# Three units of the second MLP in places of their own; VectorE adds the squares, sums ahead of last groups, adaLN tiles singly, last unit by halves

## The chip, the cores and the metric

The kernel runs on all 8 cores of one Trainium2 chip. Each core computes 128 of the 1024 tokens, and nothing is exchanged between cores. The metric is the device time in microseconds (us) of the slowest core, as the median of several runs.

## What is computed

The reference is one sample through two layers and a final norm, in fp32. Cut to what matters here:

```python
def modulate(x, g, shift, scale):
    return rmsnorm(x, g) * (1 + scale) + shift
h, hc = x, ctx                                   # 1024 latent tokens, 256 context tokens, width 1024
for i in range(2):
    sh1, sc1, g1, sh2, sc2, g2 = split(silu(c) @ ada_w[i] + ada_b[i], 6)     # adaLN, ada_w 1024 x 6144
    if i == 0:                                   # states of the context first, then the latent tokens
        h = h + g1 * hybrid_mixer(modulate(h, norm_mix_g[0], sh1, sc1), ...)
    else:
        h = h + g1 * conformer_conv(modulate(h, norm_mix_g[1], sh1, sc1), ...)
    h = h + g2 * square(relu(modulate(h, norm_mlp_g[i], sh2, sc2) @ mlp_w1[i])) @ mlp_w2[i]
return rmsnorm(h, final_norm_g)
```

`hybrid_mixer` is one input projection (z, x, B, C, dt, u, v), a short convolution with silu, a bidirectional state-space scan over chunks of 128 tokens, a spatial gate, and an output projection. `conformer_conv` is a projection with a sigmoid gate, a depthwise convolution of 31 taps, a layer norm, silu and a projection.

## The kernel before

Activations stand with channels on the 128 partitions: 8 tiles of channels by 1350 columns at first (the core's own window, seven other chunks and two of context), later the 158 columns of a window (128 tokens and 15 on each side), in the last MLP 128.

Each engine runs its own hand-written list in program order, and semaphores join them. TensorE (PE) multiplies, in this order: sums of squares of the first norm (`SQ_SUMS`, L527), adaLN columns of the first norm (`ada_products`, L507, and `ada_turn`, L516) between the dt and B projections (L540, L544), C and B (L560), eight x units in high and low parts (`project_parts`, L574 to L576) with the scan of earlier heads between them (`turn_x`, L585 and L621; `scan`, L633 to L645), v (L688), z and gu (`gate`, L705), s (L727), out (L740), the norms (`h_sums`, L747), the first MLP (`mlp`, L761 and L772), pw1 (L834), a part of the convolution (L841), pw2 (L862), the second MLP in three products of high and low parts (`mlp_in_parts`, L791 and L804), turning (L812), and the last norm.

Weights come as 113 units of 128 x 2048 fp32 (1 MB; an x unit is half of one) over SyncE's queue (SP, L449 and L451). `SLOT` tells where a unit lies: 4 places in `ring`, and 2 more at the end of `big` once that is free. SP issues units in order; ahead of each it waits until the unit that had the place is used up (`PREV`, L440 and L442). In between it issues x, `few` (all small parameters and the triangles, 974 KB), `w_b` (1 MB) and others.

The other 80 adaLN tiles (128 x 1024, 512 KB) come over GpSimd's queue (POOL, L481), each issued when VectorE has used the tile that had its buffer: 2 buffers until `ADA_SMALL` tiles, 5 from then on. VectorE (DVE) reduces one with a single instruction (`ada_tile`, L1234). `modulations(n)` puts n of them at a place of its list: in x unit m `MODS_X[m]` of them, then 4 in the z stage, 8 in the out stage, 21 in `squares`, and 2 ahead of each of 7 groups of the first MLP's second product; `ada_bias` and `scale_gain` (L1571 to L1575) stand ahead of the last group's addition.

At a norm of h, DVE adds a group to h (`add_to_h`, L1547), ScalarE (ACT) squares it (L1143), PE sums the eight tiles over partitions (L747), ACT makes the reciprocal root (L1114, L1116), DVE multiplies (L1553), ACT adds the shift (L1150). In the x stage ACT rounds a unit's weights to the high part (`x_weights_high`, L1016), and DVE makes the low part (`x_weights_low`, L1432), for which `project_parts` waits:

```python
                if 1 <= m < KT - 1:
                    x_weights_low(m + 1)
...
                convolve(4 + m)
...
                if m >= 1:
                    weigh_tiles(m - 1)
                scan_product(m)
```

`weigh_tiles` (L1397, L1402) reads the PSUM banks that `turn_x` fills, and both `scan` and the next `turn_x` wait for it (`xw_ready`). At the end ACT and DVE each copy half of the last product (L1223, L1663), PE turns it in 8 tiles, DVE adds, the last norm follows, DVE writes 8 tiles of the output (L1668), and SP stores each (L467).

## Time and profile before

| | |
|---|---|
| median of 3 runs | 759.32 us (758.68 to 760.98) |
| profiled execution, its own time | 764.98 us |
| span of its slowest core, core 3 | 763.2 us |
| spans of the other cores | 749.3 to 761.7 us |
| PE busy | 699.3 us, 92% |
| DVE, ACT, POOL busy | 465.0, 342.1, 56.4 us |
| HBM traffic of the core | 169.93 MB read, mean 223 GB/s |

The profile is one execution, of the slowest core unless another is named. A span runs from the core's first to its last instruction; the time of an execution has 1.8 us more around it. Starts are us from the span's start. "PEclk" is the TensorE clock that the throttle granted: 1.00 is 2.4 GHz, 0.50 is 1.2 GHz. An fp32 matmul has two records.

### The profile page before, as it was taken

To read this page: it belongs to the slowest core of one execution; us is meant where nothing else is said; L and a number is where in the kernel's file an instruction comes from. 1 tells how busy PE (TensorE), PEld (TensorE's weight loads), DVE (VectorE), ACT (ScalarE), POOL (GpSimd) and SP (SyncE) were. 2 spreads that over 40 slices of the span, in tenths; PEclk is the share of its full clock that TensorE was granted. 3 is DMA by queue.
4 is the path that set the end of the run, shared out by engine and by line. 5 is a ranking of instruction groups with operands and counts; after the bars stand their busy time and mean duration, and the time that the engine had idled before them with its cause. 6 is when DMAs were issued, how large, how long until landed. Compare 5 with 4: busy or idle time off the path is not lost.

```text
span 763.2 us, 12465 instructions; the slowest of 8 cores (749.3 to 763.2 us)
## 1 busy us (share of the span) xinstructions
PE 699.3 (92%) x4389; PEld 621.4 (81%) x4389; DVE 465.0 (61%) x839; ACT 342.1 (45%) x591; POOL 56.4 (7%) x92
## 2 busy tenths in 40 slices
PE   1799999899999989989998999899969988999996
PEld 0345579788889879979998999899959977788884
DVE  1253889878999786426434453332236984588884
ACT  4545665665566567114202111391021016578762
POOL 0000000111111000010010111111000000022000
PEclk9989999899999989999999999999989997999999
DMA  8994011656564554399899999999976601999960
GB/s 242 336 307 126 28 17 48 176 151 162 154 158 118 178 167 166 105 304 338 285 321 360 313 331 343 332 322 344 347 271 225 218 1 56 326 310 340 344 278 28
DMA packets 34572, 171.28 MB, mean 224 GB/s; under 512 B 3760, under 2 KB 8016, under 8 KB 20816
## 3 DMA queue, kind: packets, MB, share of 16 engines
q1 hardware_dynamic: 21472, 125.66, 49.5%
q0 software_dynamic: 11520, 41.95, 17.7%
q10 hardware_dynamic: 1520, 2.89, 1.6%
q8 instruction: 36, 0.59, 0.3%
q14 instruction: 24, 0.20, 0.1%
HBM read 169.93 MB, written 0.54 MB: 223 GB/s over the span
## 4 chain that ended last, share of the span: by engine, by line
PE 66%; DMA 20%; DVE 5%; issue 5%; ACT 2%; SPq 1%; DVEq 0%; ACTq 0%; POOLq 0%
DMA adar<-ada 14%; DMA ring<-units 6%; PE PS L791 6%; PE PS L804 6%; PE PS L688 5%; PE PS L574 5%; PE PS L575 5%; PE PS L576 5%; PE PS L740 5%; PE PS L761 4%; PE PS L834 4%; PE PS L705 4%; PE PS L633 4%; PE PS L560 3%; PE PS L544 2%
## 5 line engine op out<-in xcount | busy, mean ns | idle before, releaser
L1234 DVE SCALAR_TENSOR_TENSOR adar<-adar,csil 128x1024 f32<-128x1024 f32 x62 | 75.6, 1220 | 65.5 <-DMA adar<-ada 65.5
L575 PE MATMUL PS<-u_low,ring_parts 128*128 128x450 f32 x192 | 71.4, 372 | 0.0
L1379 DVE SCALAR_TENSOR_TENSOR arena<-arena,few_s 128x1152 f32<-128x1152 f32 (+1 forms) x88 | 68.7, 847 | 0.6
L481 POOL DMA_DIRECT2D adar<-ada x62 | 32.9, 531 | 417.6 <-DVE adar L1234 317.0
L772 PE MATMUL PS<-big,ring 128*128 128x158 f32 x384 | 52.6, 298 | 3.3 <-ACT zt L1175 2.7
L772 PEld LDWEIGHTS PS<-big,ring 128*128 128x128 f32 x384 | 51.9, 189 | 3.8 <-issue 3.7
L1639 DVE TENSOR_TENSOR w_lo<-ring,w_hi 128x2048 fp32r<-128x2048 f32 x20 | 45.8, 2292 | 12.8 <-ACT w_hi L1158 12.8
L1158 ACT ACTIVATE w_hi<-ring 128x2048 fp32r<-128x2048 f32 x20 | 38.4, 1922 | 18.0 <-PE PS L791 6.6
L1143 ACT ACTIVATE wd<-sm 128x158 f32<-128x158 f32 (+1 forms) x32 | 9.3, 319 | 82.6 <-DVE sm L1547 82.5
L761 PE MATMUL PS<-xsw,ring 128*128 128x158 f32 x320 | 44.0, 298 | 2.0 <-ACT xsw L1150 2.0
L761 PEld LDWEIGHTS PS<-xsw,ring 128*128 128x128 f32 x320 | 43.4, 189 | 2.3 <-issue 2.2
L705 PE MATMUL PS<-arena,ring 128*128 128x158 f32 x256 | 36.7, 306 | 3.7 <-DMA ring<-units 3.7
L705 PEld LDWEIGHTS PS<-arena,ring 128*128 128x128 f32 x256 | 36.2, 197 | 3.9 <-issue 3.9
L575 PEld LDWEIGHTS PS<-u_low,ring_parts 128*128 128x128 f32 x192 | 37.1, 193 | 2.9
L1175 ACT ACTIVATE zt<-PS 128x158 f32<-128x158 f32 x32 | 9.6, 303 | 64.5 <-PE PS L761 42.8
L1607 DVE SCALAR_TENSOR_TENSOR wtt<-y,few_s,wtt 128x128 f32<-128x128 f32 x135 | 37.4, 345 | 0.2 <-DVE yo L1607 0.2
L1234 DVE SCALAR_TENSOR_TENSOR prod<-prod,csil 128x1024 f32<-128x1024 f32 x18 | 22.0, 1222 | 25.0 <-DMA prod<-ada 25.0
L633 PE MATMUL PS<-xw,btok 128*128 128x256 f32 x144 | 32.4, 379 | 0.0
L574 PE MATMUL PS<-ring_rows,ring_parts 128*128 128x450 f32 x72 | 28.2, 392 | 3.3 <-DVE ring_parts L1432 3.3
L527 PE MATMUL PS<-arena,eye_s 128*128 128x450 f32 x30 | 14.1, 632 | 17.7 <-DVE arena L1268 17.7
L1639 DVE TENSOR_TENSOR w_lo<-big,w_hi 128x2048 fp32r<-128x2048 f32 x12 | 27.5, 2291 | 4.6 <-ACT w_hi L1158 4.4
L1547 DVE SCALAR_TENSOR_TENSOR sm<-PS,mod,sm 128x158 f32<-128x158 f32 (+1 forms) x32 | 10.9, 362 | 31.0 <-PE PS L740 22.7
(289 smaller groups left out, 1557.3 us busy)
## 6 DMA issues: line engine op xcount, KB each, us to landing
ring<-units SPq DMA_DIRECT2D x77, 1024.0 KB, 10.7
adar<-ada POOLq DMA_DIRECT2D x62, 512.0 KB, 6.5
big<-units SPq DMA_DIRECT2D x28, 1024.0 KB, 9.2
prod<-ada POOLq DMA_DIRECT2D x18, 512.0 KB, 18.0
big<-xT SPq DMA_DIRECT2D x8, 675.0 KB, 12.6
ring<-units SPq DMA_DIRECT2D x8, 512.0 KB, 4.6
abc<-acsD SPq DMA_DIRECT2D x8, 316.0 KB, 5.5
prod<-wb SPq DMA_DIRECT2D x1, 1024.0 KB, 26.5
```

What stands on the lines that cost most here:

```text
L574: pe.matmul(PS[:, b, 0:SEG], w_high[:, k, :], high.rearrange("p a n -> p (a n)"), start=k == 0, stop=False)
L575: pe.matmul(PS[:, b, 0:SEG], w_high[:, k, :], low, start=False, stop=False)
L633: ins = pe.matmul(PS[:, 6, 0:2 * P].rearrange("p (d e) -> p d e", d=2), btok[:, c, g * P:(g + 1) * P], xw[:, :, c * P:(c + 1) * P], start= ...
L705: ins = pe.matmul(PS[:, b, 0:WIN], w[:, k, m % 2 * P:(m % 2 + 1) * P], uwin[:, k, :], start=k == 0, stop=k == KT - 1)
L761: ins = pe.matmul(PS[:, b, 0:WIN], w[:, k, m % 2 * P:(m % 2 + 1) * P], vb[:, k, :], start=k == 0, stop=k == KT - 1)
L772: ins = pe.matmul(PS[:, b, 0:WIN], w[:, k % 16, :], hid[:, k, :], start=k == 0, stop=k == HT - 1)
L791: ins = pe.matmul(PS[:, b, :], x[:, k, :], w[:, i * CHUNK:(i + 1) * CHUNK], start=k == 0 and n == 0, stop=k == KT - 1 and n == 2)
L804: ins = pe.matmul(PS[:, 6 + half, :], x[:, k, :], w[:, c0:c0 + D // 2], start=k == 0 and n == 0, stop=k == HT - 1 and n == 2)
L1158: act.activation(w_hi[j % PART_BUFS][:, :], slot(SLOT[no]), ACT.Copy).then_inc(S["w_high"], 1)
L1234: dve.scalar_tensor_tensor(out=w, in0=w, scalar=1.0, in1=csil[:, :], op0=ALU.mult, op1=ALU.mult, accum_out=mod[:, t:t + 1]).then_inc(S["ad ...
L1379: ins = dve.scalar_tensor_tensor(out=dst, in0=src, scalar=w, in1=dst, op0=ALU.mult, op1=ALU.add)
L1639: dve.tensor_tensor(w_lo[buf][:, :], slot(SLOT[no]), w_hi[buf][:, :].bitcast(F32), ALU.subtract).then_inc(S["w_parted"], 1)
```

## The change

What it does, part by part:

- **Squares of the first norm.** DVE adds seven of the squared tiles into two sums as ACT makes them (five adds into tile 0, one of the last two). PE sums two tiles instead of five, and signals each of its three segments. ACT makes the root of a segment as soon as its sum is there, and DVE multiplies the first tile by segments.
- **First loads.** `few` is loaded without the triangles, which follow behind the fifth adaLN unit; `w_b` in two halves, the second behind the third unit.
- **x stage.** `x_weights_high(2)` and `x_weights_low(2)` move from x unit 1 into x unit 0. An adaLN tile stands at each of up to six places of an x unit, one of them in the middle of `convolve`. 35 tiles instead of 33 are done in this stage.
- **First MLP.** One tile instead of two ahead of each group of the second product; the bias and gains stand one group earlier; the last five tiles follow `h_norm(1)`, before the gates of pw1.
- **Sums.** At three norms PE sums the first five squared tiles ahead of the last group. The first two groups of the first product of MLP 1 and pw1 go together, tile of vb by tile (`both`).
- **Places.** Three units of the second MLP lie in the first 4096 columns of `big` and in `spare_rows`. They are issued once the last group of the first MLP is done.
- **End.** The last unit's products go half by half, ACT copies the first half meanwhile. DVE multiplies by `fin_g` ahead of the root. The output is multiplied and stored by pairs of tiles.

The diff, cut to its core:

```diff
-SQ_SUMS = [("sq_paired", 1, 0), ("sq_paired", 2, 2), ("sq_paired", 3, 0), ("sq_ready", 7, 2), ("sq_ready", 8, 3)]
+SQ_IN = (0, 1, 2, 3, 1, 2, 3, 1)
+SQ_SUMS = ((5, 0), (6, 1))
...
+    if _first <= _u < _first + EXTRA:
+        _s = RING1 + _u - _first
...
-MODS_X = [3, 5, 5, 5, 5, 4, 4, 2]
+MODS_X = [(0, 0, 1, 1, 0, 1)] + [(1, 1, 1, 0, 1, 1)] * 6 + [(0, 0, 1, 0, 0, 1)]
...
+    more += [big[:, 0:UNIT], big[:, UNIT:2 * UNIT], spare_rows[:, :, :].rearrange("p a b -> p (a b)")]
...
+                elif SLOT[no] >= RING1:
+                    sp.wait_ge(group_done, GROUP["h2", 0, KT - 1])
...
+                first, rest = slice(0, FEW["tri"][0]), slice(*FEW["tri"])
                 if no == UNIT_NO["ada0", 0]:
-                    sp.dma_start(few[:, :], few_d).then_inc(S["par_loaded"], 16)
+                    sp.dma_start(few[:, first], few_d[:, first]).then_inc(S["par_loaded"], 16)
                 if no == UNIT_NO["ada0", 1]:
-                    sp.dma_start(w_b.rearrange("p k c -> p (k c)"), wb_d).then_inc(S["wb_loaded"], 16)
+                    sp.dma_start(w_b[:, 0:4, :].rearrange("p k c -> p (k c)"), wb_d[:, 0:D]).then_inc(S["wb_loaded"], 16)
+                if no == UNIT_NO["ada0", 2]:
+                    sp.dma_start(w_b[:, 4:8, :].rearrange("p k c -> p (k c)"), wb_d[:, D:2 * D]).then_inc(S["wb_rest"], 16)
+                if no == UNIT_NO["ada0", 4]:
+                    sp.dma_start(few[:, rest], few_d[:, rest]).then_inc(S["few_rest"], 16)
...
+            for k in range(0, KT, 2):
+                sp.wait_ge(S["o_ready"], k // 2 + 1)
+                sp.dma_start(out[:, k:k + 2, :], ap[:, k:k + 2, 0:P]).then_inc(S["out_stored"], 16)
...
+            def h_sums_first(norm, width):
+                for k in range(SUM_FIRST):
+                    pe.wait_ge(S["hsq_ready"], norm * KT + k + 1)
+                    pe.matmul(PS[:, 7, 0:width], ones, sqw[:, k, 0:width], start=k == 0, stop=False)
...
             for m in range(KT):
+                if m == KT - 1:
+                    h_sums_first(0, WIN)
...
+                if k >= 4:
+                    act.wait_ge(S["sq_added"], k - 3)
+                act.activation(sqx[SQ_IN[k]], u[:, k, :], ACT.Square).then_inc(S["sq_ready"], 1)
...
+                act.wait_ge(S["sq_used"], s + 1)
                 steps.mark(act.activation(seg, PS[:, s, 0:SEG], ACT.Ln, bias=EPS, scale=1.0 / D))
+                steps.settle()
+                act.activation(seg, seg, ACT.Exp, scale=-0.5).then_inc(S["rstd_ready"], 1)
...
+                if m == 0:
+                    x_weights_high(2)
...
+            for k in range(1, KT - 2):
+                dve.wait_ge(S["sq_ready"], k + 1)
+                if k > 1:
+                    dve.wait_ge(S["sq_added"], k - 1)
+                dve.tensor_tensor(sqx[0], sqx[0], sqx[SQ_IN[k]], ALU.add).then_inc(S["sq_added"], 1)
+            dve.wait_ge(S["sq_ready"], KT)
+            dve.tensor_tensor(sqx[1], sqx[1], sqx[3], ALU.add).then_inc(S["sq_added"], 1)
...
-                convolve(4 + m)
+                convolve(4 + m, lambda: modulations(next(some)))
                 if m == 0:
                     token_weights()
+                    x_weights_low(2)
...
                 if m < KT - 1:
-                    modulations(2)
-                else:
-                    ada_bias(48, N_ADA)
+                    modulations(1)
+                if m == KT - 2:
+                    ada_bias(48, N_ADA - KT)
...
             h_norm(1, 0, WIN, 3)
+            modulations(5)
+            ada_bias(N_ADA - KT, N_ADA)
...
+            for k in range(0, KT, 2):
+                dve.tensor_tensor(ap[:, k:k + 2, 0:P], ap[:, k:k + 2, 0:P], rs[:, 0:1, 0:P].to_broadcast([P, 2, P]), ALU.mult).then_inc(S["o_ready"], 1)
```

How the order moves, at three places. First DVE in x unit 0 and at the start of unit 1, before (L1379 is a tap of `convolve`, L1358 `token_weights`, L1476 the masked scores, L1389 `scan_product`):

```order
L1358 TENSOR_TENSOR wt<-off,dtm 128x9x8x2 x2
L1234 SCALAR_TENSOR_TENSOR adar,mod<-adar,csil 128x1024
L1476 TENSOR_TENSOR sm<-PS,few_s 79x316 x4
L1389 TENSOR_TENSOR wd<-wd,sm 79x1264
L1234 SCALAR_TENSOR_TENSOR adar,mod<-adar,csil 128x1024 x2
L1432 TENSOR_TENSOR ring_parts<-ring,ring_parts 128x1024
L1234 SCALAR_TENSOR_TENSOR adar,mod<-adar,csil 128x1024 x2
```

And with the change (L1438 is a tap, L1493 `x_weights_low`, L1284 an adaLN tile, L1417 `token_weights`, L1539 the scores, L1450 `scan_product`):

```order
L1417 TENSOR_TENSOR wt<-off,dtm 128x9x8x2 x2
L1493 TENSOR_TENSOR ring_parts<-ring,ring_parts 128x1024
L1284 SCALAR_TENSOR_TENSOR adar,mod<-adar,csil 128x1024
L1539 TENSOR_TENSOR sm<-PS,few_s 79x316 x4
L1284 SCALAR_TENSOR_TENSOR adar,mod<-adar,csil 128x1024
L1450 TENSOR_TENSOR wd<-wd,sm 79x1264
L1284 SCALAR_TENSOR_TENSOR adar,mod<-adar,csil 128x1024 x2
L1438 SCALAR_TENSOR_TENSOR arena<-arena,few_s 128x1152
L1438 SCALAR_TENSOR_TENSOR arena<-arena,few_s 128x158
```

The low part of x unit 2 stood behind three adaLN tiles and `scan_product`; now it stands ahead of them all. In front of `weigh_tiles` stands the same work in both orders.

Second, DVE at the end of the first MLP, before (L1246 is `ada_bias`, L1250 `scale_gain`, L1585 the first gate of pw1):

```order
L1547 SCALAR_TENSOR_TENSOR sm<-PS,mod,sm 128x158
L1234 SCALAR_TENSOR_TENSOR adar,mod<-adar,csil 128x1024 x2
L1547 SCALAR_TENSOR_TENSOR sm<-PS,mod,sm 128x158
L1246 TENSOR_TENSOR mod<-mod,few_s 128x48
L1250 SCALAR_TENSOR_TENSOR gain<-mod,few_s 128x8 x2
L1575 TENSOR_TENSOR gb<-mod,few_s 128x8
L1547 SCALAR_TENSOR_TENSOR sm<-PS,mod,sm 128x158
L1553 SCALAR_TENSOR_TENSOR xsw<-sm,gain,rs 128x158 x8
L1585 TENSOR_TENSOR zt<-zt,few_s 128x158
```

And with the change (L1611 is `add_to_h`, L1617 the multiplication of the norm, L1651 the first gate):

```order
L1611 SCALAR_TENSOR_TENSOR sm<-PS,mod,sm 128x158
L1284 SCALAR_TENSOR_TENSOR prod,mod<-prod,csil 128x1024
L1296 TENSOR_TENSOR mod<-mod,few_s 128x40
L1300 SCALAR_TENSOR_TENSOR gain<-mod,few_s 128x8 x2
L1639 TENSOR_TENSOR gb<-mod,few_s 128x8
L1611 SCALAR_TENSOR_TENSOR sm<-PS,mod,sm 128x158 x2
L1617 SCALAR_TENSOR_TENSOR xsw<-sm,gain,rs 128x158 x8
L1284 SCALAR_TENSOR_TENSOR adar,mod<-adar,csil 128x1024 x3
L1284 SCALAR_TENSOR_TENSOR prod,mod<-prod,csil 128x1024 x2
L1296 TENSOR_TENSOR mod<-mod,few_s 128x8
L1651 TENSOR_TENSOR zt<-zt,few_s 128x158
```

The bias and gains, and four tiles, no longer stand between the last three additions; five tiles and a short bias stand behind the norm.

Third, PE at the same norm, before:

```order
L772 MATMUL PS<-big,ring 128x158 x64
L772 MATMUL PS<-big 128x158 x32
L772 MATMUL PS<-big,ring 128x158 x64
L747 MATMUL PS<-wd,eye_s 128x158 x8
L834 MATMUL PS<-xsw,big 128x158 x32
```

And with the change (L812 is the second product, L746 and L752 the sums, L784 `both`):

```order
L812 MATMUL PS<-big,ring 128x158 x64
L812 MATMUL PS<-big 128x158 x32
L812 MATMUL PS<-big,ring 128x158 x32
L746 MATMUL PS<-wd,eye_s 128x158 x5
L812 MATMUL PS<-big,ring 128x158 x32
L752 MATMUL PS<-wd,eye_s 128x158 x3
L784 MATMUL PS<-xsw,big 128x158 x16
```

Five of the eight sums now stand ahead of the last group of 32 matmuls. The out stage and pw2 show the same.

## Rows read from the trace of the kernel before

**Rows 1.** Page: the first line, and the last of interest in part 6 (DMA issues).

```profile
span 763.2 us, 12465 instructions; the slowest of 8 cores (749.3 to 763.2 us)
...
adar<-ada POOLq DMA_DIRECT2D x62, 512.0 KB, 6.5
```

**Rows 2.** Span and clock of core 1.

```profile
core 1: 755.0 us, clock 0.973
```

**Rows 3.** Timeline of core 3's start: start, us, engine, [idle before <-releaser].

```profile
15.49 7.10 PE L527 MATMUL PS<-arena,eye_s 128*128 128x450 f32 x12 [15.49 <-DVE arena L1268]
...
24.78 7.04 PE L527 MATMUL PS<-arena,eye_s 128*128 128x450 f32 x18 [2.19 <-DVE arena L1268]
...
20.42 5.11 ACT L890 ACTIVATE arena<-big 128x1350 f32<-128x1350 f32 x4 [3.49 <-PE PS L527]
...
34.83 1.57 DVE L1282 TENSOR_TENSOR big<-big,arena 128x1350 f32<-128x1350 f32 x1 [10.20 <-ACT arena L898]
...
39.86 1.93 PE L507 MATMUL PS<-ring,cst 128*32 128x256 f32 x16 [1.88 <-DMA ring<-units]
```

**Rows 4.** DMA: the third adaLN unit, issued at 10.25: KB, us to landing.

```profile
ring<-units SPq DMA_DIRECT2D x1, 1024.0 KB, 29.4
```

**Rows 5.** Core 3 by stretch: us, busy PE, PEld, DVE, ACT, POOL, PEclk, DMA share, GB/s.

```profile
20.00:40.00 20.00, 12.84 (x65) 5.81 (x67) 5.76 (x11) 10.36 (x14) 0.00 (x0) 0.93 1.00 341
```

**Rows 6.** PE and DVE, x units 0 to 2, timeline.

```profile
140.63 0.71 PE L574 MATMUL PS<-ring_rows,ring_parts 128*128 128x450 f32 x1 [3.31 <-DVE ring_parts L1432]
...
139.16 1.22 DVE L1432 TENSOR_TENSOR ring_parts<-ring,ring_parts 128x1024 fp32r<-128x1024 f32 x1
143.82 1.22 DVE L1234 SCALAR_TENSOR_TENSOR adar<-adar,csil 128x1024 f32<-128x1024 f32 x1 [3.44 <-DMA adar<-ada]
...
154.52 2.61 DVE L1402 TENSOR_TENSOR xw<-PS,wt 128x1152 f32<-128x1152 f32 x2
```

**Rows 7.** Chain of waits, x units 2 to 4: start, us, what.

```profile
158.25 0.98 PE PS L585 x9
...
180.00 0.99 PE PS L585 x9
...
186.32 0.73 PE PS L645 x4
...
201.78 1.17 PE PS L585 x9
```

**Rows 8.** PE of core 3 by stretch: us, busy, PEclk, DMA share, GB/s.

```profile
142.00:144.00 2.00, 2.00 (x7) 0.50 0.87 356
...
556.00:558.00 2.00, 1.81 (x14) 1.00 1.03 336
```

**Rows 9.** DMA issued from 120 to 150 us: adaLN tiles, KB, us to landing.

```profile
adar<-ada POOLq DMA_DIRECT2D x5, 512.0 KB, 5.2
```

**Rows 10.** The norm behind the first MLP, DVE and PE, timeline.

```profile
560.45 1.22 DVE L1234 SCALAR_TENSOR_TENSOR adar<-adar,csil 128x1024 f32<-128x1024 f32 x1 [4.44 <-DMA adar<-ada]
...
562.44 0.37 DVE L1547 SCALAR_TENSOR_TENSOR sm<-PS,mod,sm 128x158 f32<-128x158 f32 x1
...
573.11 0.32 DVE L1585 TENSOR_TENSOR zt<-zt,few_s 128x158 f32<-128x158 f32 x1 [5.48 <-ACT zt L1194]
...
566.24 10.58 PE L834 MATMUL PS<-xsw,big 128*128 128x158 f32 x64 [1.99 <-ACT xsw L1150]
```

**Rows 11.** Waits of PE on core 6: us, times, longest.

```profile
PE PS L747 <- ACT wd L1143: 3.3, 2, 2.9
```

**Rows 12.** The norm behind out, timeline.

```profile
409.57 2.31 PE L747 MATMUL PS<-wd,eye_s 128*128 128x158 f32 x16
...
410.32 0.34 ACT L1143 ACTIVATE wd<-sm 128x158 f32<-128x158 f32 x1 [3.97 <-DVE sm L1547]
```

**Rows 13.** The end, DVE and SP, timeline.

```profile
757.64 2.19 DVE L1668 SCALAR_TENSOR_TENSOR y<-sm,few_s,rs 128x128 f32<-128x128 f32 x8 [2.00 <-ACT rs L1116]
...
758.07 3.65 SPq L467 DMA_DIRECT2D out<-y  x8
```

More of the change, by code:

```diff
@@ L720, in _, with h_sums_last @@
                     ins.then_inc(S["stat_done"], 1)
+            SUM_FIRST = 5
+            def h_sums_first(norm, width):
+                for k in range(SUM_FIRST):
+                    pe.wait_ge(S["hsq_ready"], norm * KT + k + 1)
+                    pe.matmul(PS[:, 7, 0:width], ones, sqw[:, k, 0:width], start=k == 0, stop=False)
+            def h_sums_last(norm, width):
+                for k in range(SUM_FIRST, KT):
+                    pe.wait_ge(S["hsq_ready"], norm * KT + k + 1)
+                    ins = pe.matmul(PS[:, 7, 0:width], ones, sqw[:, k, 0:width], start=False, stop=k == KT - 1)
+                ins.then_inc(S["stat_done"], 1)
             pe.wait_ge(S["sg_loaded"], 16 * 3)
@@ L741, in _, with both @@
                 ins.then_inc(group_done, 1)
-            def h_sums(norm, width):
+            def both(first, second, w, columns, n):
+                banks = [begin(first), begin(second)]
                 for k in range(KT):
-                    pe.wait_ge(S["hsq_ready"], norm * KT + k + 1)
-                    ins = pe.matmul(PS[:, 7, 0:width], ones, sqw[:, k, 0:width], start=k == 0, stop=k == KT - 1)
-                ins.then_inc(S["stat_done"], 1)
+                    pe.wait_ge(S["vb_ready"], n * KT + k + 1)
+                    for b, c in zip(banks, columns):
+                        ins = pe.matmul(PS[:, b, 0:WIN], w[:, k, c:c + P], vb[:, k, :], start=k == 0, stop=k == KT - 1)
+                        if k == KT - 1:
+                            ins.then_inc(group_done, 1)
             def mlp():
-                h_sums(0, WIN)
-                for m in range(HT):
+                h_sums_last(0, WIN)
+                full_unit(pe, UNIT_NO["w1_0", 0])
+                both(("h1", 0), ("h1", 1), weights(UNIT_NO["w1_0", 0], 2 * P), (0, P), 0)
+                for m in range(2, HT):
                     no = UNIT_NO["w1_0", m // 2]
@@ L794, in mlp_in_parts @@
                         turn_chunk(q - 1)
-                for j in range(FIRST, PARTED):
+                for j in range(FIRST, PARTED - 1):
                     hi, lo = w_hi[j % PART_BUFS], w_lo[j % PART_BUFS]
@@ L807, in mlp_in_parts @@
                         turn_chunk(CHUNKS - 1)
-                pe.wait_ge(S["otok_ready"], 2)
+                hi, lo = w_hi[(PARTED - 1) % PART_BUFS], w_lo[(PARTED - 1) % PART_BUFS]
+                pe.wait_ge(S["w_parted"], PARTED)
+                for half in range(2):
+                    for i in range(2):
+                        c0 = i * D + half * D // 2
+                        for n, (x, w) in enumerate(((hid_hi, hi), (hid_hi, lo), (hid_lo, hi))):
+                            ins = pe.matmul(PS[:, 6 + half, :], x[:, HT - 2 + i, :], w[:, c0:c0 + D // 2], start=False, stop=i == 1 and n == 2)
+                    ins.then_inc(group_done if half else S["half_done"], 1)
                 for m in range(KT):
+                    if m % 4 == 0:
+                        pe.wait_ge(S["otok_ready"], m // 4 + 1)
                     b = begin(("h2", 1, m))
@@ L822, in _ @@
             mlp()
-            h_sums(1, WIN)
-            for t in range(KT):
+            h_sums_last(1, WIN)
+            full_unit(pe, UNIT_NO["pw1", 0])
+            both(("pa", 0), ("pg", 0), weights(UNIT_NO["pw1", 0], 2 * P), (0, P), 1)
+            for t in range(1, KT):
                 no = UNIT_NO["pw1", t]
@@ L864, in _ @@
             mlp_in_parts()
-            h_sums(3, P)
+            h_sums_first(3, P)
+            h_sums_last(3, P)
         @block.scalar
@@ L1221, in _ @@
                     hidden_high(n // 2 - 2)
-            read(("part", PARTED - 1))
+            act.wait_ge(S["half_done"], 1)
             act.activation(otok[:, 0:D // 2], PS[:, 6, :], ACT.Copy).then_inc(S["otok_ready"], 1)
@@ L1479, in _ @@
                     weigh_tiles(m - 1)
+                modulations(next(some))
                 scan_product(m)
```

89 lines of the change are left out of this document (46 added, 43 removed).

## The prediction

> **What bounds the kernel now.** I read the first line of the page and the spans of the cores, then TensorE's waits, then the chain of waits and the timelines around each wait. The slowest core spans 763.2 us [rows 1], the execution takes 764.98 us, and the median of the runs is 759.32 us, 5.7 us lower. PE is busy for 699.3 us of the span, so the time is PE's work and some twenty gaps. Cores differ by up to 14 us: core 1 takes 755.0 us [rows 2]. Five places matter here:
>
> - The start. PE sums squares from 15.49 in two goes with a gap [rows 3]. The 6 matmuls of the first go take 7.10 us (1.18 us each), the 9 of the second 7.04 us (0.78 us each). Only then comes the root (DVE starts on it at 34.83). And at 39.86 PE waits for the third adaLN unit, issued at 10.25 and landed 29.4 us later [rows 3, 4], behind some 5 MB at 341 GB/s [rows 5].
> - x unit 2. PE waits 3.31 us for its low weights, which DVE makes at 139.16 to 140.4 [rows 6]. The clock then stands at 0.50 (1.2 GHz) [rows 8]. The unit takes from 140.63 to 158.25, 17.6 us [rows 6, 7]; a later one takes from 187.05 (186.32 + 0.73) to 201.78, 14.7 us [rows 7]. So the gap costs 3.3 us and the lower clock 2.9 us.
> - The norm behind the first MLP. PE's last group ends at 557.8 [rows 8]; DVE waits for an adaLN tile until 560.45, adds the last two groups afterwards (the last at 562.44), and PE goes on at 566.24 [rows 10], 8.4 us later.
> - The norm behind out, where DVE is in time: the sums begin at 409.57, before the last group's end is quite out (about 409.7), and end at 411.88, 2.2 us behind it; the last tile is squared at 410.66 (410.32 + 0.34) [rows 12].
> - The end. From 757.64 DVE needs 2.19 us for 8 output tiles; SP issues 8 stores in 3.65 us from 758.07, 0.46 us each, and is the later of the two [rows 13].
>
> The second MLP, where the three new places are used, has no wait of PE for a load.
>
> **The change part by part.**
>
> *Start.* ACT's last four squares waited 3.49 us for PE and end at 25.5 (20.42 + 5.11) [rows 3]. PE no longer holds them, but x still has to arrive, so I leave the end at 25.5. DVE's last add (1350 columns, 1.57 us [rows 3]) ends at 27.1, and PE's last three matmuls at 29.5 to 30.7 (3 of 0.78 or 1.18 us), against 31.7. The roots go by segments beside them: about 0.5 us for each of two steps, the last done near 31.8 instead of 34.7, and DVE ends the first tile a third of 1.57 us later, at 32.4 instead of 36.4. That is 4.0 us. The third unit is the other condition: ahead of it 888 of 1948 columns of `few` and half of `w_b` are gone, 0.98 MB, which is 2.9 us at 341 GB/s, and its landing at 39.7 becomes 36.8. The first tile's path (turning, gain, ACT's two passes, masks) ends near 36.9, and the matmuls on it stand a unit's products later, as before. The load decides: **−3.1 us**. Bounds: 0, if the load comes no earlier, and −4.5, with less work at the lower clock; if only the load came earlier, the wait's 1.9 us [rows 3]. The second half of `w_b` and the triangles land long before they are used, at x tile 4 and in `sums`; the cover is some 20 us.
>
> *x stage.* The low part of unit 2 now follows `token_weights`, near 133.5, so the 3.31 us go and the unit runs from 137.3 to 152.1 (14.7 us). What is late next is `turn_x(1)`: it waits for `weigh_tiles(0)`, which before ended at 157.1 (154.52 + 2.61) [rows 6], 1.1 us ahead of PE. The order listing shows the same instructions of DVE ahead of it in both orders: six tiles, scores, `scan_product`, low part, convolution. Only the waits for tile loads can shrink, and they were 0.2 and 3.44 us [rows 6]. So DVE's end lies between 153.5 and 157.1. A tile's load takes about 5.2 us [rows 9], two buffers are in use, and POOL issues 0.6 us after a use. Tile 2 then lands about 0.5 us late, and tile 3, used next, 2.7 us late, which makes 156.8. PE would idle for 4.7 us, longer than the 3.31 us after which the clock stood at 0.50, so I charge the 2.9 us again. Then 156.8 + 2.9 against 158.25: **+1.4 us**. Bounds: −4.7 (loads hidden, no fall of the clock) and +1.8. In units 2 to 6 DVE has 19.5 us of work (5 tiles instead of 4 or 5) and some 2 us of waits for a tile in a period of 21.8 us [rows 7]; I cost it at nothing, and PE covers it by 0.3 us only.
>
> *Sums ahead.* At the norm behind out, the sums took 2.2 us, with the last square (0.95 us behind the group) hidden under the first seven. Now five sums (1.4 us) stand ahead of the group, and behind it PE must wait for that square, then one sum: 1.4 + 0.95 + 0.27 = 2.6 us. **+0.4 us**, and the same at the norm behind pw2 (+0.4): the work is moved, and the cover of the square is lost. Bounds 0 and +0.6.
>
> *Norm behind the first MLP.* One tile a group is 10 us for a load, so DVE is no longer late, and nothing stands between the last additions. From the last group's old end: 2.6 us as above, then root, multiplication and shift with 1.99 us of idle PE [rows 10], 4.6 us instead of 8.4. **−3.8 us.** The clock behind it I take as unchanged. The five tiles behind `h_norm(1)` are 6 us of DVE; the first gate waited 5.48 us [rows 10], and the next ones waited too, so DVE catches up by the second gate: 0. If loads were late there, convolution would shift by that much (bound +2).
>
> *`both`.* PE needs 0.6 us for a tile of vb, ACT delivers one in 0.4: 0. *Places.* No load is waited for by PE in that stage: 0. ACT's wait for the third unit ahead of the squares goes, and no one waited for it. Bounds 0 and −0.5.
>
> *End.* By halves ACT's copy is hidden, but DVE's copy of the second half now follows two additions and ends 0.7 us later than before, while four tiles are turned ahead of it: 0, bounds ±0.5. Four stores of 0.46 us end 1.8 us earlier than eight, and DVE's four double tiles (between 0.32 for 158 columns [rows 10] and twice 0.27) keep ahead of them: **−1.9 us** with the first tile's start.
>
> Sum: −3.1 + 1.4 + 0.4 + 0.4 − 3.8 − 1.9 = −6.6 us. The profiled execution would go from 764.98 to 758.4 us, the median from 759.32 to **752.7 us**. About 0.3% (2.3 us) is what a measurement of this kernel can tell from no change.
>
> **The rivals.**
>
> *A. The x stage gains (chance 0.16).* Spaced tiles land in time, DVE ends `weigh_tiles(0)` near 153.5 to 155, and the clock holds. For it: of the two tiles that DVE wanted there one came with only 0.2 us of wait. Against: the other took 3.44 us. −4.7 instead of +1.4: 746.6 us.
>
> *B. The usual slowest core has not the long wait behind the first MLP (0.18).* PE on core 6 waited 3.3 us [rows 11], on core 1 not at all. The median lies 5.7 us under the profiled execution, so such waits may be shorter there. Then the −3.8 us shrinks to between −2 and +0.4. At the latter: 756.9 us. Half of this case is within 0.3%.
>
> *C. Slower: DVE becomes the bound of the x stage (0.08).* Five tiles in every unit, with the fourth buffer reused after only 3.8 us of other work (outputs, a tile, the low part). At 5.2 us a load, plus 0.6 us to issue, DVE's period is 21.5 us of 21.8. It decides from 5.5 us of landing on; each us more costs PE 1 us in each of five units. Over the whole kernel the median is 6.5 us [rows 1]. At 8 us it is +12.5 us, and 765.2 us in sum.
>
> *D. The half loads at the start save nothing (0.08).* If a load of half a MB there takes as long as a whole one, the third unit lands at 39.7 as before, PE waits for it as before, and the earlier root is hidden: 0 instead of −3.1, 755.8 us. For it: nothing before the change shows a half load between full ones while the queue is full. Against: the adaLN tiles, half a MB too, land in 5.2 us [rows 9]. The Trainium skill (DMA: Bandwidth & Descriptors, Rules for kernel authors) asks for at least 1 MiB per DMA, which speaks against splitting `few` and `w_b`.
>
> **How the numbers follow.** My forecast has 0.50, A 0.16, B 0.18, C 0.08, D 0.08. Faster by over 0.3%: 0.50 + 0.16 + 0.08 + half of B and a little = 0.84. Within 0.3%: the rest of B and the edge of C, 0.09. Slower by over 0.3%: 0.07. The range reaches down to A (746.6) and up past B (756.9) to the bound of the gates (+2) on the forecast with B: 746.5 to 758.0; outside lie C and a sum of all lower bounds.
>
> **What would show it.** The third adaLN unit's products begin near 37, not 39.9. The wait of L574 for the low weights is gone, and a wait of 4 to 5 us for `weigh_tiles` stands at the second `turn_x`, with the clock at 0.50 behind it; a wait below 3 us there is rival A. PE's gap from the last group of the first MLP to pw1 is near 3.2 us with no adaLN tile on the chain. At out and pw2 PE waits 0.4 us for the last square. Four stores end the program. The prediction is wrong if turning waits for DVE in x units 3 to 7 (C), or if the gates of pw1 begin later than the groups allow.

## The result and the profile after

The changed kernel takes 758.85 us (median of 22 runs) against 760.97 us of the kernel before in the same rounds. The ratio is 0.9961 with a 95% interval of 0.9944 to 0.9978: 3.0 us of 759.32 less (1.7 to 4.3), where 6.6 us were forecast. It leaves out executions in which a die (four of the cores) ran at a lower clock, and so do all means and "slowest core" numbers below; means called "by dies" are taken over the single dies that did not. The time that it stands for is 759.32 x 0.9961 = 756.4 us; both that and the forecast's 752.7 us are faster than before.

The profiled execution of the changed kernel took 756.85 us against 764.98 us, 8.1 us less, more than forecast. So either the profiles or the median mislead. First the stretches, from the start of each group's first matmul, as the mean of the eight cores of either profiled execution:

| stretch of PE | before | after | difference | forecast |
|---|---|---|---|---|
| start to the C projections | 74.1 | 71.5 | -2.6 | -3.1 |
| C to the seventh turned x unit | 193.6 | 192.3 | -1.3 | +1.4 |
| from there to out | 101.7 | 100.8 | -0.9 | 0 |
| out and its norm | 38.8 | 39.6 | +0.8 | +0.4 |
| first MLP and its norm | 150.5 | 147.9 | -2.6 | -3.8 |
| pw1 to pw2 | 70.9 | 70.4 | -0.5 | 0 |
| pw2 and its norm | 20.6 | 21.0 | +0.5 | +0.4 |
| second MLP | 93.8 | 94.4 | +0.6 | 0 |
| last group to the end | 11.3 | 9.6 | -1.7 | -1.9 |
| sum | 755.3 | 747.5 | -7.8 | -6.6 |

The sum is near, but by errors that partly cancel: the x stage came out 2.7 us better than forecast and the first MLP 1.2 us worse. The rows of the changed kernel stand behind these lines. The page's first lines and the spans of its cores:

```profile
span 755.1 us, 12441 instructions; the slowest of 8 cores (734.6 to 755.1 us)
PE 692.3 (92%) x4371; PEld 618.6 (82%) x4371; DVE 470.3 (62%) x843; ACT 342.3 (45%) x591; POOL 56.1 (7%) x92
```
```profile
core 0: 744.6 us, clock 0.980
...
core 3: 734.6 us, clock 0.985
...
core 6: 755.1 us, clock 0.970
```

PE's timeline at the start (core 6, columns as in [rows 3]):

```profile
23.18 6.96 PE L541 MATMUL PS<-arena,eye_s 128*128 128x450 f32 x12 [23.18 <-DVE arena L1319]
...
36.63 1.93 PE L521 MATMUL PS<-ring,cst 128*32 128x256 f32 x16 [1.24 <-DMA ring<-units]
```

The sums end at 30.1, inside the 29.5 to 30.7 forecast, and the third adaLN unit's products begin at 36.6 (39.86 in [rows 3]; forecast 36.9). The x stage, PE and then DVE, same core:

```profile
152.50 1.17 PE L602 MATMUL PS<-eye_s,arena 128*128 128x128 f32 x9 [3.38 <-DVE xw L1463]
```
```profile
136.21 1.23 DVE L1284 SCALAR_TENSOR_TENSOR adar<-adar,csil 128x1024 f32<-128x1024 f32 x1 [0.28 <-DMA adar<-ada]
...
139.14 1.23 DVE L1284 SCALAR_TENSOR_TENSOR adar<-adar,csil 128x1024 f32<-128x1024 f32 x1 [1.69 <-DMA adar<-ada]
...
149.74 2.61 DVE L1463 TENSOR_TENSOR xw<-PS,wt 128x1152 f32<-128x1152 f32 x2
```

As forecast, the wait for the low weights [rows 6] has given way to one of the second `turn_x` for `weigh_tiles(0)`, 3.2 to 4.0 us on the eight cores. The norm behind the first MLP, PE and DVE:

```profile
553.61 0.70 PE L752 MATMUL PS<-wd,eye_s 128*128 128x158 f32 x4
...
554.84 0.51 PE L752 MATMUL PS<-wd,eye_s 128*128 128x158 f32 x2 [0.54 <-ACT wd L1193]
...
557.61 7.40 PE L784 MATMUL PS<-xsw,big 128*128 128x158 f32 x32 [2.26 <-ACT xsw L1200]
```

No adaLN tile stands in it, PE waits 0.5 us for the last square, and the stretch from the last group's end to pw1 is 3.8 us on every core. The +0.6 us of the second MLP, forecast at 0, is a matter of the clock at its start. PE of core 6 of the changed kernel, and of core 0 of before, each in the first microseconds of that stage (us, busy, PEclk, DMA share, GB/s):

```profile
652.00:656.00 4.00, 4.00 (x12) 0.57 0.02 4
```
```profile
648.00:652.00 4.00, 4.00 (x19) 1.00 0.94 301
```

In the changed kernel all eight cores have 3.4 us at 1.2 GHz there, and the stage takes 94.2 to 94.5 us. In before four cores have it (94.5 to 94.7 us) and four do not (93.0 us). The end has four stores:

```profile
750.63 1.43 DVE L1742 TENSOR_TENSOR y<-y,rs 128x256 f32<-128x256 f32 x4 [0.57 <-ACT rs L1166]
751.13 1.99 SPq L481 DMA_DIRECT2D out<-y  x4
```

### The profile page after: what moved, and what is told of

It reads as the page before. It is cut to its first block, busy times and chain, and to the rows that moved or that the text cites. A ratio compares the mean times of both kernels' runs of the same rounds, so it can differ in the third digit from the quotient of the medians.

```text
span 755.1 us, 12441 instructions; the slowest of 8 cores (734.6 to 755.1 us)
## 1 busy us (share of the span) xinstructions
PE 692.3 (92%) x4371; PEld 618.6 (82%) x4371; DVE 470.3 (62%) x843; ACT 342.3 (45%) x591; POOL 56.1 (7%) x92
## 4 chain that ended last, share of the span: by engine, by line
PE 69%; DMA 12%; DVE 8%; issue 7%; ACT 2%; SPq 1%; DVEq 0%; ACTq 0%; POOLq 0%
PE PS L812 9%; DMA ring<-units 6%; PE PS L831 6%; PE PS L844 6%; DMA prod<-ada 5%; PE PS L706 5%; PE PS L775 5%; PE PS L651 4%; PE PS L591 3%; PE PS L592 3%; PE PS L593 3%; PE PS L577 3%; PE PS L723 3%; PE PS L799 3%; DVE wtt L1673 3%
## 5 line engine op out<-in xcount | busy, mean ns | idle before, releaser
L1284 DVE SCALAR_TENSOR_TENSOR adar<-adar,csil 128x1024 f32<-128x1024 f32 x62 | 75.5, 1221 | 36.5 <-DMA adar<-ada 36.1
L1438 DVE SCALAR_TENSOR_TENSOR arena<-arena,few_s 128x1152 f32<-128x1152 f32 (+1 forms) x88 | 69.3, 850 | 0.6
L1611 DVE SCALAR_TENSOR_TENSOR sm<-PS,mod,sm 128x158 f32<-128x158 f32 (+1 forms) x32 | 11.2, 365 | 86.8 <-PE PS L812 48.0
L812 PE MATMUL PS<-big,ring 128*128 128x158 f32 x384 | 54.0, 303 | 4.3 <-ACT zt L1225 4.3
L812 PEld LDWEIGHTS PS<-big,ring 128*128 128x128 f32 x384 | 53.5, 194 | 4.5 <-issue 4.5
L1705 DVE TENSOR_TENSOR w_lo<-ring,w_hi 128x2048 fp32r<-128x2048 f32 x19 | 43.6, 2293 | 8.5 <-ACT w_hi L1208 8.4
L1208 ACT ACTIVATE w_hi<-ring 128x2048 fp32r<-128x2048 f32 x19 | 36.5, 1924 | 11.3 <-PE PS L844 7.6
L799 PE MATMUL PS<-xsw,ring 128*128 128x158 f32 x288 | 39.3, 297 | 0.0
L799 PEld LDWEIGHTS PS<-xsw,ring 128*128 128x128 f32 x288 | 39.0, 190 | 0.0
L592 PEld LDWEIGHTS PS<-u_low,ring_parts 128*128 128x128 f32 x192 | 36.3, 189 | 2.7
L723 PEld LDWEIGHTS PS<-arena,ring 128*128 128x128 f32 x256 | 34.6, 189 | 2.6 <-issue 2.6
L651 PE MATMUL PS<-xw,btok 128*128 128x256 f32 x144 | 34.1, 393 | 0.0
L651 PEld LDWEIGHTS PS<-xw,btok 128*128 128x128 f32 x144 | 27.9, 198 | 3.8
L1284 DVE SCALAR_TENSOR_TENSOR prod<-prod,csil 128x1024 f32<-128x1024 f32 x18 | 21.9, 1221 | 12.8 <-DMA prod<-ada 12.6
L541 PE MATMUL PS<-arena,eye_s 128*128 128x450 f32 x12 | 7.0, 748 | 23.2 <-DVE arena L1319 23.2
```

Of the source, the lines that this page charges most:

```text
L592: pe.matmul(PS[:, b, 0:SEG], w_high[:, k, :], low, start=False, stop=False)
L651: ins = pe.matmul(PS[:, 6, 0:2 * P].rearrange("p (d e) -> p d e", d=2), btok[:, c, g * P:(g + 1) * P], xw[:, :, c * P:(c + 1) * P], start= ...
L723: ins = pe.matmul(PS[:, b, 0:WIN], w[:, k, m % 2 * P:(m % 2 + 1) * P], uwin[:, k, :], start=k == 0, stop=k == KT - 1)
L799: ins = pe.matmul(PS[:, b, 0:WIN], w[:, k, m % 2 * P:(m % 2 + 1) * P], vb[:, k, :], start=k == 0, stop=k == KT - 1)
L812: ins = pe.matmul(PS[:, b, 0:WIN], w[:, k % 16, :], hid[:, k, :], start=k == 0, stop=k == HT - 1)
L1284: dve.scalar_tensor_tensor(out=w, in0=w, scalar=1.0, in1=csil[:, :], op0=ALU.mult, op1=ALU.mult, accum_out=mod[:, t:t + 1]).then_inc(S["ad ...
```

## The experiments

**Theory 1**: the profiled execution of before was a long one, and usually there was less to take. **Theory 2**: the mean core gained 7 us in every execution, but the time is that of the slowest of eight, and the cores of the changed kernel differ more. A name with b_ is the kernel before with one thing of the change, one with a_ the changed kernel with one thing altered. Results stand in one table behind the edits of the first two sets of runs; its last two rows belong to edits that are shown further on.

*b_again*, no edit:

> The kernel before, unchanged, so that its executions can be read core by core beside those of the changed one. Theory 1 (the profiled execution of before was a long one): over the executions the mean span of the eight cores is near 752 us, not the 755.3 us of the profiled one, and in the new profile fewer than five of the eight cores wait over 6 us between the last group of the first MLP and pw1. Then the edits took off less than 7.8 us because there was less to take. Theory 2 (the slowest core is not the mean core): the mean of the cores is 755 to 757 us, so the change took 7 us off the mean core, and the slowest core of an execution gave only 3 us, because the cores of the changed kernel differ more among themselves: here the slowest stands less than 6 us over the mean, in the changed kernel 7.6 us.

*b_tiles*:

```diff
-                if m < KT - 1:
-                    modulations(2)
-                else:
-                    ada_bias(48, N_ADA)
+                if m < KT - 1:
+                    modulations(1)
+                if m == KT - 2:
+                    ada_bias(48, N_ADA - KT)
...
             h_norm(1, 0, WIN, 3)
+            modulations(7)
+            ada_bias(N_ADA - KT, N_ADA)
```

> Before, with the adaLN tiles of the first MLP singly and seven of them behind the norm. The prediction's step says that the stretch from the last group of the first MLP to pw1 becomes 4.1 us on every core (8.4 us before on the slowest), 3.8 us less. Theory 1: the mean core gains 1 to 2.5 us, since usually only some cores have the long wait (ratio 0.998). Theory 2: the mean core gains 3 us, and the slowest under 1 us.

*a_nofirst*: `SUM_FIRST = 0` for 5, and `start=k == 0` in `h_sums_last`.

> The changed kernel with all eight sums behind the last group again at the norms behind out, the first MLP and pw2. By the prediction's step of sums ahead each of the three places costs 0.4 us now; the traces of before and after have 0.8 us at out. So this kernel is 1.2 to 2.4 us shorter on the mean core than the changed one: a mean of 747 to 748 us against 749.3 us, ratio to before near 0.994. The rival: sums ahead are free, since they fill a gap of TensorE; then nothing changes, or it is 1 us longer.

*a_xlight*:

```diff
-MODS_X = [(0, 0, 1, 1, 0, 1)] + [(1, 1, 1, 0, 1, 1)] * 6 + [(0, 0, 1, 0, 0, 1)]
+MODS_X = [(0, 0, 1, 1, 0, 0), (0, 1, 1, 0, 1, 1)] + [(1, 1, 1, 0, 1, 1)] * 5 + [(0, 0, 1, 0, 0, 1)]
-            modulations(5)
+            modulations(7)
```

> The changed kernel with two adaLN tiles fewer on VectorE ahead of the first weigh_tiles, and seven instead of five behind the norm of the first MLP. If the wait of TensorE at the second turn_x (3.4 us, and the lower clock behind it) comes from these tiles and their loads, it goes: 3 to 4.4 us less in x unit 2, 0 elsewhere, ratio to before near 0.991. The rival: the wait is of the convolution and the weights that stand there as well; then under 1 us goes.

*b_start*: the squares, the root by segments, and `few` and `w_b` in two loads each, as in the diff of the change.

> Before, with the part of the change at the start alone (sums of squares on VectorE, root by segments, few and w_b in two loads each). The prediction's step is 3.1 us, of which the profile of the changed kernel shows 2.6 us on the mean core. Theory 2 (the norm behind the first MLP holds the early cores until their loads are there): the mean core starts the C projections 2.6 us earlier and keeps at most 1.5 us of it behind that norm, because the load queue is full there and the gap between the last group and pw1 grows by the rest; the slowest core gains under 1 us, ratio 0.998 to 1.000. Rival: the 2.6 us stay to the end, ratio 0.9965.

*b_x*: `MODS_X` in six places, one of them inside `convolve`, and both parts of `x_weights(2)` moved, as in the diff.

> Before, with the part of the change in the x stage alone. The prediction's step is +1.4 us, from the first turn_x to the third; the profiles of before and after have 43.7 and 42.9 us there, and 0.7 us less in the two units behind. So the mean core gains about 1.5 us up to the last x unit if this part did it alone, and by theory 2 nothing of it is left behind the norm of the first MLP on the cores that wait for tiles there. If the prediction's step was right and something else of the change gave the 1.5 us, the stage is 0 to 1.4 us longer here.

*a_hlight*:

```diff
-                    modulations(1 if m % 3 else 0)
+                    modulations(1 if m % 3 and m < 26 else 0)
-                    modulations(1)
+                    modulations(2 if m < 4 else 1)
```

> The changed kernel with the last four adaLN tiles of the squares stage moved to the first groups of the second half of the first MLP. On its slowest core TensorE waits 4.3 us at the turn of the two halves, and VectorE stands 3 us for a tile ahead of each of the last squares. If these tiles are what holds it, the first half becomes 69.1 to 71 us on every core, where it is 69.1 to 75.1 now, 2 to 3 us less on the mean core and more on the slowest, ratio to before 0.991 to 0.993. Rival: the load queue is full through the whole MLP, so the time comes back as a wait further on, at the last groups or at the norm, and nothing is gained.

*a_three*: a_nofirst, a_xlight and a_hlight together.

> The changed kernel with all three: sums behind the last group, two tiles fewer ahead of the first weigh_tiles, and the end of the squares stage without tiles. If each of them acts by itself, 1.7 + 5.2 + 2.5 us come off the changed kernel's mean core: 740 us, ratio to before near 0.979. If the full load queue of the first MLP takes back what the x stage gives (the kernel with fewer tiles ahead of weigh_tiles had 1.9 us more in the first half of the MLP), it stays at 744 us and 0.985.

Mean core and slowest core are means over the executions; n counts these. Before is that of the same set of runs.

| kernel | n | mean core | slowest core | before: mean, slowest | ratio, 95% interval |
|---|---|---|---|---|---|
| changed kernel | 13 | 749.2 | 755.8 | - | 0.9961, 0.9944 to 0.9978 |
| b_again | 9 | 756.4 | 760.2 | 756.0, 760.0 | 1.0003, 0.9976 to 1.003 |
| b_tiles | 9 | 754.1 | 759.1 | 756.0, 760.0 | 0.999, 0.997 to 1.0009 |
| a_nofirst | 11 | 748.6 | 755.9 | 756.0, 760.0 | 0.9947, 0.9928 to 0.9966 |
| a_xlight | 6 | 744.1 | 750.3 | 756.0, 760.0 | 0.9874, 0.9845 to 0.9903 |
| b_start | 10 | 756.0 | 761.0 | 757.9, 762.6 | 0.9983, 0.995 to 1.0016 |
| b_x | 9 | 755.4 | 762.6 | 757.9, 762.6 | 0.9993, 0.9961 to 1.0025 |
| a_hlight | 4 | 747.2 | 753.5 | 757.9, 762.6 | 0.9875, 0.984 to 0.991 |
| a_three | 4 | 746.0 | 751.5 | 757.9, 762.6 | 0.9844, 0.9814 to 0.9874 |
| b_tail3 | 11 | 756.7 | 761.2 | 758.6, 763.2 | 0.9971, 0.9956 to 0.9987 |
| a_five | 5 | 738.3 | 744.6 | 758.6, 763.2 | 0.9754, 0.9726 to 0.9782 |

**Theory 2 holds in the main, theory 1 in a part.** The mean core of before is 756 us in ordinary executions too, not the 752 of theory 1, and that of the changed kernel is 749.2. These two come from different sets of runs, and before's mean core is 755.9 to 758.6 us from set to set; in the one set that holds both kernels (*a_again2* below) the difference is 6.1 us by dies. The slowest core stands 4.0 to 4.7 us above the mean in before and 6.6 us above it in the changed kernel, so of 6 to 7 us only 3.0 reach the time. Theory 1 is right in two points: only four cores of b_again wait over 6 us at that norm, where the profile of before had five, and the 1.9 us of b_tiles on the mean core lie in its range of 1 to 2.5, not at the 3 of theory 2. What held the cores of before together is seen in b_again. Per core, the end of the first MLP's last group and the stretch from there to pw1:

| core | 0 | 1 | 2 | 3 | 4 | 5 | 6 | 7 |
|---|---|---|---|---|---|---|---|---|
| last group's end | 557.1 | 542.5 | 557.3 | 546.5 | 544.8 | 553.1 | 556.1 | 556.0 |
| to pw1 | 4.1 | 13.3 | 4.1 | 11.9 | 9.4 | 9.8 | 4.1 | 4.1 |

Cores 1, 3 and 4 are early and wait 9.4 to 13.3 us, while cores 0, 2, 6 and 7 are late and have 4.1 us. Core 5 is the exception: it arrives at 553.1, still waits, and is the last to reach pw1 (562.8) and the slowest of that execution. In b_start only the two earliest cores (544.8 and 545.1) wait over 5 us, in b_tail3 the earliest (549.3) has 10.7 us and no other over 5.2. DVE of core 1, and then that of core 2, in the same stretch:

```profile
545.97 1.22 DVE L1234 SCALAR_TENSOR_TENSOR adar<-adar,csil 128x1024 f32<-128x1024 f32 x1 [3.52 <-DMA adar<-ada]
...
549.96 1.23 DVE L1234 SCALAR_TENSOR_TENSOR adar<-adar,csil 128x1024 f32<-128x1024 f32 x1 [2.77 <-DMA adar<-ada]
```
```profile
549.53 1.23 DVE L1234 SCALAR_TENSOR_TENSOR adar<-adar,csil 128x1024 f32<-128x1024 f32 x1 [3.02 <-DMA adar<-ada]
...
554.46 1.23 DVE L1234 SCALAR_TENSOR_TENSOR adar<-adar,csil 128x1024 f32<-128x1024 f32 x1 [3.69 <-DMA adar<-ada]
...
557.37 0.38 DVE L1547 SCALAR_TENSOR_TENSOR sm<-PS,mod,sm 128x158 f32<-128x158 f32 x1 [0.84 <-PE PS L772]
```

The last two tiles come by a timetable of their own, one each 4 to 5 us. On core 1, whose PE was done at 542.5, DVE still needs two of them; on core 2 they are used 1.6 us before PE is done. The likely reason is in the DMA rows of core 1, from 470 to 560 us (DMA share and GB/s by slice, then the issues with KB and us to landing):

```profile
DMA  9999999999999999999999999999999999899940
GB/s 359 328 337 340 326 317 339 342 326 319 328 282 337 353 344 319 320 339 364 337 340 360 322 328 340 331 339 350 359 348 319 348 346 331 320 348 291 328 146 7
...
adar<-ada POOLq DMA_DIRECT2D x8, 512.0 KB, 21.7
```

The core's DMA engines are full at some 340 GB/s, and a tile takes 21.7 us instead of 5.2 [rows 9]. The Trainium skill (DMA: Bandwidth & Descriptors, Specifications and Rules for kernel authors) puts a core's share of HBM at about 358 GB/s, and says that queues of different issuing engines share the same 16 DMA engines. The trace agrees: all but two of its full slices have 317 to 364 GB/s, with the loads of SP and of POOL in them. So a place that waits for tiles draws the early cores back and mostly leaves the late ones alone. No run changed the rate of the loads, so this is read from the traces and not tested by itself. If only the excess over 4.1 us (4.4 in b_start) is taken away, the last core to reach pw1 gains 566.2 - 560.6 = 5.6 us in the profile of before, but 562.8 - 561.4 = 1.4 in b_again and nothing in b_start and b_tail3. The profiled execution of before was one in which the late cores 3, 5 and 6 waited as well (10.0, 9.7 and 8.2 us). b_tiles, which takes away this wait alone, has mean core -1.9, slowest -0.9 us; the interval of its ratio includes 1. Its slowest core stands 5.0 us above the mean, 1.0 us more than in before, so this wait accounts for a part of the 6.6 us only.

The other parts: b_start -1.9 and -1.6 us, b_x -2.5 and 0.0 (mean and slowest core; both intervals include 1). Most of b_x's gain is at that norm too: all eight cores have 4.1 us there, since two tiles more are taken in the x stage, and its slowest core stands 7.3 us above its mean one, in before 4.7. Its stretch from C to the seventh turned x unit is 193.9 us, no shorter than the 193.6 of before. b_start kept more than the 1 us expected; its executions scatter too much to tell 1.6 from 0.9.

**The parts of the changed kernel.** a_nofirst gains as expected at out, where the stretch with its norm takes 38.8 us again instead of 39.6, and at the start of the second MLP, where three cores are back at 93.0 us. With the sums ahead (the changed kernel, a_xlight, a_hlight) every core is above 94. But its mean core is 0.6 us shorter, below the 1.2 to 2.4 expected, its ratio 0.0014 lower, inside the intervals. a_xlight confirms its theory, with more than the 3 to 4.4 us expected (ratio 0.9874 for 0.991): the second x unit takes 15.9 us on all eight cores instead of 20.1, the next 21.8 instead of 22.8, and 5.1 us of the mean core are gone. In a_hlight the first half of the MLP takes 69.0 to 71.3 us, in the changed kernel 69.1 to 75.1, and nothing comes back later; its ratio of 0.9875 is better than the 0.991 to 0.993 expected. The changed kernel's core 6 shows why: a wait of PE at the turn of the halves (us, times, longest), and DVE's timeline ahead of it:

```profile
PE PS L812 <- ACT zt L1225: 4.3, 1, 4.3
```
```profile
474.53 1.23 DVE L1284 SCALAR_TENSOR_TENSOR prod<-prod,csil 128x1024 f32<-128x1024 f32 x1 [2.82 <-DMA prod<-ada]
...
475.68 0.32 DVE L1623 TENSOR_TENSOR big<-zt 128x158 f32<-128x158 f32 x1
...
479.12 1.23 DVE L1284 SCALAR_TENSOR_TENSOR prod<-prod,csil 128x1024 f32<-128x1024 f32 x1 [3.12 <-DMA prod<-ada]
...
480.27 0.55 DVE L1623 TENSOR_TENSOR big<-zt 128x158 f32<-128x158 f32 x2
```

The trace names ACT, but DVE stood for a tile ahead of the squares. It is the same kind of wait as that of [rows 10], at a place that the prediction did not look at.

a_three missed its 740 us (746.0), and came out where its rival had the ratio, 0.985. It reaches pw1 at 543.8 us on the mean core (552.1 in the changed kernel), and then the stretch to the convolution's matmuls takes 44.6 us instead of 36.0. On core 2, DVE and PE:

```profile
564.08 1.23 DVE L1284 SCALAR_TENSOR_TENSOR adar<-adar,csil 128x1024 f32<-128x1024 f32 x1 [6.63 <-DMA adar<-ada]
...
568.05 1.23 DVE L1284 SCALAR_TENSOR_TENSOR adar<-adar,csil 128x1024 f32<-128x1024 f32 x1 [2.74 <-DMA adar<-ada]
```
```profile
570.54 14.74 PE L884 MATMUL PS<-xsw,ring 128*128 128x158 f32 x96 [6.76 <-DVE y L1654]
```

PE is early, the last tiles are not: the wait has moved to the first gate. Two versions move the last two of the seven tiles on. *a_four2*: behind the second gate, and ahead of the second pair of convolution tiles.

> The kernel with all edits once more, for a call whose dies are undisturbed. In the call before, the cores of dies at full clock had a mean of 737.6 us. Theory 2, in its form by now: what holds cores is VectorE, when it stands for an adaLN tile while TensorE needs what is queued behind it; with all four such places gone the mean core is 738 us and the slowest of an execution 743 to 745 us, ratio to before 0.975 to 0.978.

Its ratio is 0.9705 with 0.9575 to 0.9836, from four executions against two of before. By dies the mean core took 737.4 us against 755.9 of before. The stretch from pw1 is 35.0 us again, but the one from the matmuls of cT's mean to pw2 takes 16.9 us instead of 13.5 (a_three). If the tiles delay the convolution there, moving them behind it gives this back. *a_five* does so (its edit against a_four2):

```diff
-            modulations(1)
             for tiles, following in zip(CONV_GROUPS, GATE_AT):
-                if tiles == CONV_GROUPS[1]:
-                    modulations(1)
-                    ada_bias(N_ADA - KT, N_ADA)
...
+            modulations(1)
             dve.wait_ge(S["rs_ready"], 4)
...
+            modulations(1)
+            ada_bias(N_ADA - KT, N_ADA)
             for m in range(KT):
                 add_to_h(("pw2", m), m, modc(1, 16 + m), HC, P)
```

> The kernel with all edits, with its last two deferred adaLN tiles behind the convolution (one while VectorE waits for the root of the convolution's norm, one ahead of pw2's first group). The stretch from the matmuls of cT's mean to pw2 was 16.9 us with them in the convolution and is 13.4 us in the changed kernel. If the tiles were what delayed it, it is back at 13.4 to 14 us: mean core 734 to 735 us, slowest 739 to 742 us, ratio to before 0.970 to 0.974. Rival: VectorE is as late behind the convolution, and the ratio is the 0.9705 to 0.976 of the kernel with all edits.

That stretch is 13.2 us, so it was the tiles, and the ratio is 0.9754 (0.9726 to 0.9782), 18.7 us under 759.32: the best version. Its mean core misses the expected 734 to 735 us by 3 to 4 (738.3), which is what its rival had for the ratio. a_four2 had 737.4 in another set of runs; against before of their own sets the two are 20.3 and 18.5 us shorter, and a_five cannot be called faster than a_four2. PE's waits on its slowest core, behind that of the start, show what is left:

```profile
PE PS L784 <- ACT xsw L1200: 4.2, 2, 2.3
PE PS L521 <- DMA ring<-units: 3.5, 2, 2.8
PE PS L663 <- ACT st L1024: 3.3, 1, 3.3
PE PS L812 <- ACT zt L1225: 2.9, 1, 2.9
PE PS L914 <- ACT arena L1260: 2.8, 1, 2.8
PE PS L898 <- DVE wtt L1685: 2.7, 1, 2.7
```

**The end, the places, and the changed kernel again.** The end alone, as in the diff of the change:

> The end alone, for an interval. Mean core and slowest core both gain 1.7 us, ratio 0.9975 to 0.998. Rival: under 0.5 us.

-2.0 us on the mean core and on the slowest: what is gained behind the last place that waits for tiles stays whole. The changed kernel with `EXTRA = 0`, and unaltered:

> The changed kernel without the three places once more. The prediction's step is 0, bounds 0 and 0.5 us: the mean core within 0.6 us of the changed kernel's in the same call. Rival: over 1 us longer.

> The changed kernel once more beside its variants. Mean core 7 us under before, slowest core of an execution 3 to 4.5 us under it.

By dies the mean core took 748.8 +- 0.6 us without the places (15 dies), 749.8 +- 0.4 with them (9), and 755.9 +- 0.5 in before (11). The places give nothing that could be seen (ratio without them 0.9976, 0.9892 to 1.006); the ratio of a_again2, 0.9883 (0.9769 to 0.9998), tells no more than its sign. A first try at a_four, the end, the places and the changed kernel gave no ratio, nor did a second at the end, which had 752.8 +- 0.9 us by dies (5) against the same 755.9.

## Why the prediction was wrong

- **Start, -3.1 us**: right in mechanism, too high in size. -2.6 us up to C on the mean core of this pair; over seven profiles with this part C begins at 72.7 us (71.5 to 73.5), over the five without it at 74.4 (73.8 to 75.4), which is 1.7 us. Rival D is refuted: with halves of `few` and `w_b` the third unit's products begin at 36.3 us on the mean core instead of 39.7 (37.7 in b_start). The Trainium skill (DMA: Bandwidth & Descriptors, Rules for kernel authors) asks for at least 1 MiB per DMA for the most bandwidth. These loads of half a MB show no cost of going below it; what counted was the 0.98 MB ahead of the unit.
- **x stage, +1.4 us**: wrong in sign. The pair of profiles has -1.3 us; the four profiles with this part have 193.2 us on average from C to the seventh turned unit (192.3 to 193.9), the five without it 194.2 (193.6 to 195.1), which is -1.0. The new wait was at the place named, 3.2 to 4.0 us (in a_nofirst up to 7.0) for 4.7; the lower clock behind it cost 1.6 us on the mean core (against a_xlight both units lose 5.2 us, of which 3.6 are the wait), not 2.9; and two later units that had taken 22.2 and 22.0 us on the mean core take 21.8, in b_x too, which has this part alone. This was costed at 0. Rival C did not come (21.8 us in the later units), nor did A: the wait stayed above 3 us.
- **Sums ahead, +0.4 us** each: +0.8 at out. 1.35 us were put ahead and 0.6 came off behind, so more of the move was lost than forecast. The 1.2 GHz at the start of the second MLP on every core goes with them too (+0.6, costed at 0).
- **Norm behind the first MLP, -3.8 us**: this is the step that failed. It took a wait seen on the slowest core of one execution as the gain of the slowest core of any. The mean core gained 2.6 us; the slowest core of an ordinary execution 0.9 by b_tiles, as it arrives last and rarely waits there. This is **rival B**, which had 0.18 and gave 756.9 us; 756.4 us is what the measured ratio makes. B's mechanism is right, and that its time is so near has luck in it, as the start gave less than the sum had and the x stage more. I had read in [rows 11] that core 6 waited less and core 1 not at all, and in the table that the median lay 5.7 us under the profiled execution, and still took the wait into the sum in full. The 8.4 us were a misreading as well. PE of core 3 there:

```profile
556.03 1.78 PE L747 MATMUL PS<-wd,eye_s 128*128 128x158 f32 x12
562.55 0.54 PE L747 MATMUL PS<-wd,eye_s 128*128 128x158 f32 x2 [4.75 <-ACT wd L1143]
```

What ends at 557.8 are the first six of the eight sums; the last group ended at 556.2. So that core had 10.0 us, of which 3.8 are left after the change. That 8.4 less 4.6 comes near the 3.5 us that the mean core gained between the last group and pw1 (7.3 to 3.8) is luck.
- **The sum of steps as the gain of the slowest core**: this stands behind that step. -6.6 us was about right for the mean core (-6.1 by dies in the same set of runs, -7.8 in the pair of profiles). I did not see that a wait for loads holds the early cores back, so that removing it, or gaining time ahead of it, in part only lengthens their lead: 1.0 of 1.9 us in b_tiles, all of the 2.5 in b_x, 0.3 of 1.9 in b_start. The parts alone give the slowest core -1.6 (start), 0 (x), -0.9 (tiles) and -2.0 (end); with about +1 for the sums ahead (the ratios of a_nofirst and the changed kernel) that is -3.5 us, where 3.0 were measured. It is a sum of uncertain terms, good to 1 or 2 us.
- **Five deferred tiles, 0 us, bound +2**: right for the changed kernel. In a_three, with seven and PE 8 us earlier, the bound was too small: it lost 8.6 us there.
- **End, -1.9 us; places, 0**: right (-2.0 for the end alone, no difference for the places). **`both`, 0**: no run has it alone; the second `both` waits 2.3 us, where [rows 10] had 1.99.

Not settled: why the cores differ in the first place. Much of it is there by out (4.1 us of standard deviation over the cores in the profiles of before and after, 5.6 and 6.5 at the end), with different waits and stretches at the lower clock on each core. No run here took one of those away by itself, so the rest of what the slowest core lost stays open.

## What to carry to other kernels

Where the time is that of the slowest of several cores, read a wait on all of them and set it against each core's arrival: a wait that only early cores have is worth little, and one profiled execution can show it on the wrong core. While the DMA engines are full, loads land at a pace of their own (here one tile in 4 to 5 us), and an engine that stands for one of them in program order holds everything queued behind it; look for each such place, since taking one away brings PE earlier to the next. Small independent work that waits for loads belongs behind what PE waits for, or where its engine waits anyway: such moves, with the sums put back, took the kernel from 3.0 to 18.7 us under before.
